# One SBUF tile declared three places later in a three-layer transformer kernel

### Which function is being tuned?

```python
def first_block(x, c, ada_w, ada_b, norm1_g, norm2_g, w_in, w_out,
...
    for l in range(DEPTH):
        lambda_init = 0.8 - 0.6 * math.exp(-0.3 * l)
        mod = cond @ ada_w[l] + ada_b[l]
        sh1, sc1, g1, sh2, sc2, g2 = [m[:, None, :] for m in jnp.split(mod, 6, axis=-1)]
        h = _rms_norm(x, norm1_g[l]) * (1.0 + sc1) + sh1
        pa, pb, pc, pd = _split(h @ w_in[l], GROUP_COLS)
...
        y = jnp.concatenate([ya.astype(dt), yb.astype(dt), yc.astype(dt), yd.astype(dt)], axis=-1)
        x = x + g1 * (y @ w_out[l])
        h = _rms_norm(x, norm2_g[l]) * (1.0 + sc2) + sh2
        x = x + g2 * _conv_glu_ffn(h, ffn_up[l], ffn_conv[l], ffn_conv_b[l], ffn_down[l])
    return x

def second_block(x, c, ctx, c_ctx, ...):
...
            y, yc = _gla_mixer(h, hc, gla_w_in[slot], gla_w_gate_a[slot], gla_w_gate_b[slot],
                               gla_b_gate[slot], gla_norm_g[slot], gla_w_out[slot], ctx_next)
...
        x = x + g1 * y
        h2 = _modulate(_rmsnorm(x, norm2_g[i]), sh2, sc2).reshape(n_lat, D_MODEL)
...
            f = _moe(h2, w_router, b_router, w_gate_e[i], w_up_e[i], w_down_e[i])
            x = x + g2 * f.reshape(bsz, t, D_MODEL)
    return _rmsnorm(x, final_g)
```

### Which lines change?

The declaration of w2b moves from ahead of k, cols and mod to behind them. Everything declared up to vt keeps its address; k (6311 floats in a partition), cols (352) and mod (48) start 16 KB lower; w2b, and what is laid over it, starts behind mod; cols2 and everything behind it keep theirs. Each tile starts at a multiple of 32 bytes, before and after.

```diff
         self.y = sb("y", KT, S)
         self.ring = sb("ring", 4 * FT * P)
         self.vt = sb("vt", 4, 1024)
-        self.w2b = sb("w2b", 4, 1024)
         self.k = sb("k", K_N)
         self.cols = sb("cols", C_N)
         self.mod = sb("mod", NMOD)
+        self.w2b = sb("w2b", 4, 1024)
         self.cols2 = sb("cols2", C2_N)
```

### Where does the old version spend its time?

How to read it: one execution, slowest core, us unless ns; L and a number is a source line. 1 busy time by engine, 2 the same in 40 slices (tenths; PEclk the granted TensorE clock), 3 DMA queues, 4 the chain that set the end, 5 groups by cost and what they waited for, 6 DMA issues and landing times. The chain is left out here.

```text
span 2484.1 us, 31949 instructions
## 1 busy us (share of the span) xinstructions
PE 2251.6 (91%) x11361; PEld 1819.7 (73%) x11361; DVE 1584.1 (64%) x2278; ACT 1075.5 (43%) x1628; POOL 123.9 (5%) x201
## 2 busy tenths in 40 slices
PE   6998689899999999878899999999998889799995
PEld 4776566688888777656667888888877676688884
DVE  6665656555567575565765555774643664699996
ACT  3444234443342244343344333423333433588884
POOL 0001100000000000101000000000000101011112
PEclk9999899999999999989999999998999899799997
DMA  8640000222335365100012233445624001799996
GB/s 320 221 162 5 1 35 1 85 85 93 99 104 186 115 200 201 48 1 1 35 52 85 93 98 103 156 157 184 220 85 169 1 1 44 281 410 412 412 412 237
DMA packets 95433, 348.32 MB, mean 140 GB/s; under 512 B 12360, under 2 KB 14520, under 8 KB 95056
## 3 DMA queue, kind: packets, MB, share of 16 engines
q1 hardware_dynamic: 88688, 323.67, 36.5%
q0 software_dynamic: 3888, 14.16, 1.5%
q10 hardware_dynamic: 2736, 8.92, 0.9%
HBM read 333.55 MB, written 21.54 MB: 143 GB/s over the span
## 5 line engine op out<-in xcount | busy, mean ns | idle before, releaser
L500 PE MATMUL ps<-a_hi,w_hi 128*128 128x512 f32 x1344 | 535.9, 399 | 29.1 <-DVE h_lo L406 18.1
L502 PE MATMUL ps<-a_hi,w_lo 128*128 128x512 f32 x1344 | 528.2, 393 | 0.0
L501 PE MATMUL ps<-h_lo,w_hi 128*128 128x512 f32 x1280 | 503.0, 393 | 0.0
L464 DVE TENSOR_TENSOR w_lo<-ring,w_hi 128x1024 fp32r<-128x1024 f32 x178 | 218.1, 1226 | 357.8 <-ACT w_hi L459 357.3
L459 ACT ACTIVATE w_hi<-ring 128x1024 fp32r<-128x1024 f32 x178 | 188.1, 1059 | 490.4 <-PE ps L502 484.9
L500 PEld LDWEIGHTS ps<-a_hi,w_hi 128*128 128x128 f32 x1344 | 255.6, 190 | 93.2 <-issue 27.2
L502 PEld LDWEIGHTS ps<-a_hi,w_lo 128*128 128x128 f32 x1344 | 255.4, 190 | 54.1
L501 PEld LDWEIGHTS ps<-h_lo,w_hi 128*128 128x128 f32 x1280 | 243.4, 190 | 52.3 <-issue 2.9
L3392 DVE TENSOR_TENSOR moe_w_lo<-p,moe_w_hi 128x1024 fp32r<-128x1024 f32 x204 | 238.9, 1219 | 17.1 <-ACT moe_w_hi L3489 12.1
L3489 ACT ACTIVATE moe_w_hi<-p 128x1024 fp32r<-128x1024 f32 x204 | 216.3, 1063 | 66.2 <-PE ps L3432 52.2
L2139 PE MATMUL ps<-p_lo,down_hi 128*128 128x512 f32 x352 | 136.9, 389 | 0.0
(11 more groups left out here) (648 smaller groups left out, 4209.5 us busy)
## 6 DMA issues: line engine op xcount, KB each, us to landing
ring<-in_ffn_up SPq DMA_DIRECT2D x88, 512.0 KB, 3.4
ring<-in_w_in SPq DMA_DIRECT2D x72, 512.0 KB, 5.2
p<-in_moe_gate SPq DMA_DIRECT2D x68, 512.0 KB, 8.0
p<-in_moe_up SPq DMA_DIRECT2D x68, 512.0 KB, 8.0
p<-in_moe_down SPq DMA_DIRECT2D x68, 512.0 KB, 9.1
vt<-in_ada SPq DMA_DIRECT2D x64, 512.0 KB, 3.8
p<-in_ada SPq DMA_DIRECT2D x48, 512.0 KB, 5.6
down_raw<-in_ffn_down SPq DMA_DIRECT2D x32, 704.0 KB, 4.9
```

The source lines that it names most:

```text
L464: self.c.nc.vector.tensor_tensor(self.c.w_lo[:, s % 2, :], self.c.slot(s), self.c.w_hi[:, s % 2, :].bitcast(F32), ALU.subtract).then_inc(s ...
L500: nc.tensor.matmul(bank, c.w_hi[:, s % 2, at], hi(kt), start=(kt == self.order[0]), stop=False)
L501: nc.tensor.matmul(bank, c.w_hi[:, s % 2, at], lo(kt), start=False, stop=False)
L502: return nc.tensor.matmul(bank, c.w_lo[:, s % 2, at], hi(kt), start=False, stop=(kt == self.order[-1]))
```

### How long did it take before?

| | |
|---|---|
| median of 3 runs | 2487.92 us (2485.82 to 2489.78) |
| profiled execution, its own time | 2485.82 us |
| its span in the profile | 2484.1 us |
| TensorE matmul busy | 2251.6 us (91% of the span) |
| TensorE weight load busy | 1819.7 us (73%) |
| VectorE busy | 1584.1 us (64%) |
| ScalarE busy | 1075.5 us (43%) |
| GpSimd busy | 123.9 us (5%) |
| mean granted TensorE clock | 0.961 of full speed |
| HBM read and written | 333.55 MB and 21.54 MB |

### Faster or slower?

New time over old: 1.0097, so slower.

The kernel after takes 2513.26 us (median of 4 runs, 2510.41 to 2514.53), the kernel before in the same comparison 2488.81 us (2485.82 to 2489.78). The ratio is 1.0097, with a 95% interval of 1.0083 to 1.0111: the change costs 24 us. The profiled execution has a span of 2511.9 us, against 2484.1 us.

What follows compares the result with a forecast made beforehand. The prediction took TensorE, busy for 91% of the span, to bound the kernel where w2b is used. Removed 0 us, added 0 us: 2487.9 + 0 = 2487.9 us, between 2482 and 2495 us, with 0.83 for within 0.2%.

Steps and rivals of the forecast that it cites:

- the term for the moved tile's new place: w2b and what is laid over it, 26.8 KB higher in each SBUF partition: claimed to add 0 us.
- The instructions and bytes are the same, and TensorE bounds the kernel.: Whole kernel: no other instruction or HBM byte; where w2b is used TensorE is busy for 91% of the span.
- The rows give no sign that place matters: Matmuls streaming a_hi (in w2b) and h_lo (in h) both take 389 ns in the median, so 0 us.
- The strongest way to the other side: About 3200 matmuls of a_hi and moe_he_hi slower by an estimated 1%: 13 us, 2501 us; slower by over 0.2%: chance 0.10.
- The experts: 2 x 136 matmuls of moe_he_hi, 389 ns each, counted among those that might stream more slowly from w2b's new place.
- A mirrored gain: A speedup of the matmuls, needing a delay before, but medians lie at minima; faster by over 0.2%: chance 0.07.

### Why was the prediction wrong?

The prediction was no change, 2487.9 us between 2482 and 2495; the kernel took 2513.3 us. The step that failed is the term for the moved tile's new place, put at 0 us: it was 24 us.

**The main cause.** In the old order w2b and ring, the tile that holds the split weights, both started at a multiple of 128 bytes, counted from the first tile; in the new order w2b starts 96 bytes past one, because cols (352 floats) and mod (48) stand ahead of it and their sizes are no multiples of 128 bytes. A 512-column matmul that streams one tile while its neighbours load their stationary operand from the other then comes 4 to 8 ns later to its next start: 233 ns in the mean instead of 227 ns. That holds for the 1344 triples of the linear layers that stream a_hi, 128 of the down products and 136 of the experts. The excess adds up to 28.1 us in the profiled executions, whose spans differ by 27.8 us; the medians of all runs differ by 24 us. With 32 bytes of padding ahead of w2b in its new place, so that the phases agreed again, the kernel took 2488.2 us, 1.0004 times the kernel before; with ring alone moved by 32 bytes (modulo 128) in the old order it took 2525.4 us, 41 us more than before; with everything moved by 32 bytes together it took 2486.8 us, 1.0002 times the kernel before.

**"The instructions and bytes are the same, and TensorE bounds the kernel."** Right: both pages have 31949 instructions and 348.32 MB, and TensorE's matmuls are busy for 91% of both spans. This is also why the whole loss reaches the end: in 90 us inside a linear layer TensorE is busy for all 90, so 6.5 ns a matmul are 6.5 ns of the kernel.

**"The rows give no sign that place matters", and so 0 us.** This is the step that failed. The prediction compared matmuls that stream w2b with matmuls that stream h, and found 389 ns for both. But these two tiles, and ring with them, all started at a multiple of 128 bytes: the comparison varied the place and held fixed what the change altered. The equality was true (the place indeed costs nothing measurable: the new place with the old phase took 2488.2 us) and told nothing of the phase. The addresses could have been added up from the declarations, and would have shown w2b as the one large tile to leave the multiples of 128. The Trainium skill, in "SBUF — State Buffer", section "Who interferes with whom", gives TensorE two read ports, one for the moving operand and one for the weight load, and calls them independent; it adds that TensorE never waits on anyone. The runs with one tile moved don't bear out that independence: which phase the loaded operand's tile has against the streamed one makes 6 ns of 227 ns, so here the measurement decides. The same page, in "Specifications (TRN2)", speaks of 16-byte cachelines; shifts of w2b alone by 32 and 64 bytes, both whole numbers of such lines, cost 22 and 30 us, so a rule on that line alone would have forecast no change as well.

**"The strongest way to the other side: matmuls stream more slowly from the new place, 3200 at an estimated 1%, 13 us."** The direction and the engine were right; the cause named for it, another engine at work in the same stretch of memory, was not, and its size came out at half. The term had 3200 matmuls at 4 ns. Measured were about 4800 (three in each of 1608 triples, a triple being the three products of one pair of tiles) at about 6 ns, 28 us in the profiled executions. The count was short because the matmul between two of a_hi is slowed too, though its own tile hasn't moved (393 ns instead of 389 ns in the median). That other engines have no part in it is seen in the up product of the kernel after, where some 1000 matmuls in a row come at the slow distance: while VectorE, ScalarE and GpSimd all rest it is 233.5 ns in the mean, while one of them works 233.3 ns, and while no DMA packet is under way 233.4 ns.

**The experts.** The prediction counted moe_he_hi, the experts' hidden activations in w2b, as a streamed tile. It is the loaded one there, and the weights in ring are streamed. That such matmuls slowed all the same, to 396 ns, was the sign in the trace after that the slow side need not be the streamed one.

**"A mirrored gain would need a delay in the matmuls of before, and their medians lie at their minima."** That holds for a gain, and no gain came. It says nothing on the side of a loss, for which the prediction left a chance of 0.10: that nothing delays these matmuls now does not show that they would stay so in another layout.

What stays open: what in the chip the two reads share. No run here looks inside; the runs show only which pair of addresses must agree, and that with w2b 32, 64 and 96 bytes past ring's phase a triple of the linear layers costs 13, 20 and 20 ns more. Whether 128 bytes between them would be free wasn't tried.

### What carries over to other kernels?

Where TensorE is the bound, the tile that a matmul streams and the tile that its stationary operands are loaded from should start at the same phase of 256 bytes, which 24 us of 2488 hung on here (256, because the runs leave open whether 128 would do); pad small tiles of odd size, or declare them last, so that they shift no large one. A change of a layout is costed by adding up the start addresses before and after, modulo a few powers of two, and not by comparing durations of tiles that all share one phase. Here a duration that rose at its minimum too (389 to 392 ns), with TensorE never idle and its clock unchanged, was a matter of where two operands lie and not of a wait.

### What did the runs show of the hardware?

TensorE's pace depends on how two tiles lie to each other in SBUF, the streamed one and the loaded one. The table has the matmuls in 90 us of the up product, where ring is loaded and a_hi and h_lo are streamed, and the times, each ratio against the kernel before in its own comparison:

| streamed a_hi / h_lo, bytes past ring's phase (modulo 128) | matmuls in 90 us | time | ratio to before |
|---|---|---|---|
| 0 / 0 (kernel before) | 398 | 2488.8 us | 1 |
| 0 / 0 (w2b in its new place, padded) | 399 | 2488.2 us | 1.0004 |
| 0 / 0 (everything 32 bytes later) | 399 | 2486.8 us | 1.0002 |
| 32 / 0 (w2b 32 bytes later) | 391 | 2508.0 us | 1.0085 |
| 96 / 0 (kernel after) | 387 | 2513.3 us | 1.0097 |
| 64 / 0 (w2b 64 bytes later) | 387 | 2514.6 us | 1.0121 |
| 0 / 96 (32 bytes ahead of h, 32 behind it) | 391 | 2506.6 us | 1.0081 |
| 96 / 96 (only ring moved) | 388 | 2525.4 us | 1.0165 |

Inside a triple the loss doesn't add up by the matmul: at 96 bytes, with one of three streams out of phase (0 / 96) a triple took 13 ns more, with two (96 / 0) 20 ns, with all three (96 / 96) 20 ns. The kernel with only ring moved is still the slowest because its phases are unlike in every layer and in all products of the experts.

The slow pace outlasts its cause by a few matmuls. In the kernel after, each output tile of the down product ends with triples of a_hi and the next begins with y_lo, which has not moved: the first eight distances there are 228 to 236 ns in the median, and the ninth is 227 ns again. And in one trace a like phase modulo 256 bytes was not quite free: with w2b in its new place and padded, which is 256 bytes past a multiple of 512 from ring, a triple of the experts with he loaded took 684 ns in the median instead of 680, about half a microsecond in all, while the linear layers stayed at 680 ns.

The weight loads beside these matmuls stay at 187 to 189 ns in the median in every kernel. ScalarE's write into a_hi took 613 to 620 ns and VectorE's split that reads a_hi 682 to 693 ns, with no order by phase (692 ns where w2b had its old phase again, 685 ns in the kernel after). Nor did the plain float32 matmuls that read w2b in the linear attention change: 379 ns in the median, 256 columns wide, before, after and with ring moved.
